# A conv-FFN behind an attention layer: whose queue carries the activation loads, and how far apart the weight pieces lie

**Trace summary.** One profiled execution on the slowest core, in us unless ns is written; L12 is line 12 of the kernel. 1 busy time (PEld: TensorE's weight loads), 2 busy tenths in 40 slices (PEclk: granted clock), 3 DMA queues, 4 the chain that ended last, 5 costly groups with the idle time before them and its releaser, 6 DMA issues.

```text
span 2373.9 us, 49325 instructions; the slowest of 8 cores (2360.2 to 2373.9 us)
## 1 busy us (share of the span) xinstructions
PE 2256.3 (95%) x15770; PEld 1288.3 (54%) x15770; DVE 1420.3 (60%) x2951; ACT 1081.8 (46%) x1650; POOL 985.4 (42%) x1579
## 2 busy tenths in 40 slices
PE   6889999999979999999999998996999999999998
PEld 2445555555546777777777774443444444444443
DVE  1367777777765455555555547775777445654462
ACT  3356666666674333333333335563555323442241
POOL 1133222332225566566656534543434334443433
PEclk9999999999988999999999999998999999999999
DMA  9977667775566365655643363999351322233112
GB/s 257 212 169 167 165 157 183 176 170 139 138 201 196 95 149 136 146 134 126 156 120 100 92 200 71 122 111 131 69 126 53 113 79 71 79 113 114 54 61 97
DMA packets 283485, 311.65 MB, mean 131 GB/s; under 512 B 108560, under 2 KB 231456, under 8 KB 281632
## 3 DMA queue, kind: packets, MB, share of 16 engines
q1 hardware_dynamic: 260768, 272.30, 42.5%
q0 software_dynamic: 22464, 36.18, 11.4%
HBM read 244.65 MB, written 112.47 MB: 150 GB/s over the span
## 4 chain that ended last, share of the span: by engine, by line
PE 83%; DMA 6%; DVE 4%; issue 3%; ACT 2%; SPq 2%; POOL 1%; DVEq 0%; ACTq 0%; POOLq 0%
PE psum_all L2102 24%; PE psum_all L2133 13%; PE psum_all L962 9%; PE psum_all L1663 9%; PE psum_all L1676 5%; PE psum_all L1726 5%; PE psum_all L1685 5%; PE psum_all L954 4%; PE psum_all L1672 2%; DMA t_h2b<-hx2T 2%; DMA t_wa<-w_ada 2%; DMA t_war<-w_ada 1%; PE psum_all L1044 1%; DVE t_hx L1132 1%; DVE t_rtmp L1193 1%
## 5 line engine op out<-in xcount | busy, mean ns | idle before, releaser
L2102 PE MATMUL psum_all<-t_h2b,t_wu 128*128 128x512 bf16 x2816 | 612.5, 380 | 18.0 <-DMA t_h2b<-hx2T 18.0
L2102 PEld LDWEIGHTS psum_all<-t_h2b,t_wu 128*128 128x128 bf16 x2816 | 276.0, 98 | 351.9 <-issue 22.1
L2154 ACT ACTIVATE t_ct<-psum_all,t_cv 128x512 f32<-128x512 f32 x352 | 271.4, 776 | 254.0 <-PE psum_all L2102 248.9
L2200 DVE SCALAR_TENSOR_TENSOR t_ct<-psum_all,t_cv,t_ct 128x512 f32<-128x512 f32 x352 | 260.1, 747 | 137.3 <-ACT t_ct L2154 137.3
L2207 DVE SCALAR_TENSOR_TENSOR t_ct<-psum_all,t_cv,t_ct 128x512 f32<-128x512 f32 x352 | 246.5, 743 | 0.0
L1663 PE MATMUL psum_all<-t_hx,t_wg 128*128 128x256 bf16 x1792 | 213.9, 273 | 0.0
L1783 ACT ACTIVATE t_th<-psum_all 128x512 f32<-128x512 f32 x128 | 76.4, 597 | 295.7 <-PE psum_all L1663 295.7
L962 PE MATMUL psum_all<-t_w1r,t_hx 128*128 128x512 bf16 x816 | 192.4, 380 | 10.2 <-DVE t_rtmp L1193 7.7
L1883 DVE SCALAR_TENSOR_TENSOR t_m<-t_th,psum_all 128x512 f32<-128x512 f32 x128 | 87.9, 687 | 167.7 <-PE psum_all L1676 167.5
L1663 PEld LDWEIGHTS psum_all<-t_hx,t_wg 128*128 128x128 bf16 x1792 | 174.1, 98 | 25.6
L790 ACT ACTIVATE t_PT<-t_T 128x512 bf16<-128x512 f32 (+1 forms) x192 | 114.9, 612 | 104.5 <-DVE t_T L1216 100.9
(11 more groups left out here) (192 smaller groups left out, 3810.1 us busy)
## 6 DMA issues: line engine op xcount, KB each, us to landing
t_xt<-x SPq DMA_DIRECT2D x61, 512.0 KB, 6.1
t_war<-w_ada SPq DMA_DIRECT2D x128, 128.0 KB, 3.7
x<-t_x SPq DMA_DIRECT2D x32, 512.0 KB, 6.1
t_h2b<-hx2T SPq DMA_DIRECT2D x16, 1024.0 KB, 11.7
t_x1b<-x SPq DMA_DIRECT2D x32, 512.0 KB, 4.4
y<-t_x SPq DMA_DIRECT2D x32, 512.0 KB, 2.9
t_hTlo<-hT_lo SPq DMA_DIRECT2D x8, 1408.0 KB, 10.5
hT_lo<-t_hTA SPq DMA_DIRECT2D x6, 1408.0 KB, 23.6
```

The lines of the kernel that those rows point to most:

```text
L2102: i = w.e.matmul(banks[RB[(N2 + u) % 6]][:, 0:FB], wu[:, k, part * 1408 + fp * 128:part * 1408 + (fp + 1) * 128], h2b_r[q % 2][:, k, :], s ...
L2154: w.e.activation(ct_all[:, F % 3, part, 0:FB], banks[RB[(N2 + u) % 6]][:, 0:FB], AF.Identity, scale=cw[:, fch, 2:3], bias=cbias[:, fch:fch ...
L2200: w.e.scalar_tensor_tensor(ct[:, 1:FB + 1], pu[:, 0:FB], cw[:, fch, 1:2], ct[:, 1:FB + 1], ALU.mult, ALU.add).then_inc(S5["v_c1"].sem, 1)
```

**Timings so far.**

| | before |
|---|---|
| median of three runs | 2383.45 us |
| profiled execution | 2375.41 us |
| its span, slowest core (core 4) | 2373.9 us |
| spans of the eight cores | 2360.2 to 2373.9 us |
| PE busy over the span | 95% |
| ACT busy over the span | 46% |
| mean granted TensorE clock, core 4 | 0.986 |

**Reference program.**

```python
def _conv_ffn(h, w_up, conv_w, conv_b, w_down):
    u = h @ w_up                                   # 4096 x 1024 @ 1024 x 5632
    n = u.shape[1]
    pad = CONV_W // 2
    up = jnp.pad(u, ((0, 0), (pad, pad), (0, 0)))
    u = sum(up[:, i:i + n] * conv_w[i] for i in range(CONV_W)) + conv_b
    a, val = jnp.split(u, 2, axis=-1)
    return (jax.nn.silu(a) * val) @ w_down         # 4096 x 2816 @ 2816 x 1024

x = x + g2 * _conv_ffn(_modulate(_rmsnorm(x, norm2_g), sh2, sc2), w_up, conv_w, conv_b, w_down)
return _rmsnorm(x, final_norm_g)
```

**Modification.** The function that loads a block of activations is renamed and, from pass 1 on, called by ScalarE behind the first step of the pass before, instead of by SyncE ahead of its store. The block of pass 0 stays on SyncE. The weight pieces are issued behind steps 12, 18, 24, ... 54 instead of 12, 17, 22, ... 47; their number and sizes stay (eight pieces: six of t_wu and two of t_wd). No wait inside the functions is altered.

```diff
             if j == NJ + 1:
                 w.wait_ge(S2["p_g"], 8 * 14)
-                sp5_load(w, 0)
+                h2b_load(w, 0)
...
-    def sp5_load(w, q):
+    def h2b_load(w, q):
         t0 = blk5(q) * FB
...
     def sp5(w):
         for q in range(NQ):
-            if q + 1 < NQ:
-                sp5_load(w, q + 1)
             g = q - NB5
             if q < NB5:
                 sp5_hst(w, q)
...
     def act5(w):
         for q in range(NQ):
             for F in range(11 * q, 11 * q + 11):
+                if F % 11 == 1 and q + 1 < NQ:
+                    h2b_load(w, q + 1)
                 act5_c0(w, F)
                 if F % 11 > 0:
                     act5_si(w, F - 1)
...
             if F < 4:
                 pool5_drain(w, F)
-            if 12 <= F < 52 and F % 5 == 2:
-                pool5_wu(w, F // 5 - 2)
+            if 12 <= F < 60 and F % 6 == 0:
+                pool5_wu(w, F // 6 - 2)
```

**Effect.** Change in run time: -0.49%.

The changed kernel took 2371.36 us against 2383.78 us of the kernel before, medians of six runs each; the ratio is 0.9951, with a 95% interval of 0.9936 to 0.9965. Every ratio in this document is of undisturbed runs alone; the medians and ranges are of all runs, and those of the first four experiments hold many executions in which the cores of one die had a lower granted clock than the others.

The account below looks back on a forecast made before the run. PE was taken to set the FFN's time, apart from one wait for a load. Removing it saves 18 us; up to 3 us of clock stands against 2 to 3 us of remaining wait: 2383.45 - 18 = about 2365 us, range 2359 to 2377.

Parts of the forecast that it names:

- The reason of the lateness: FFN, sixth block's load: 49.6 us behind a 35.1 us store and beside w_down; after the change inside its 32 us.
- The sum: Whole kernel: 2383.45 - 18 = about 2365 us, returned clock set against a remaining wait.
- the cores' own waits: FFN, PE waiting for the sixth block's load: removed from each core's span, slowest core about 2356 instead of 2373.9 us.
- up to 3 us of clock: After the wait, 880 matmuls took 192.9 us against 190 at full speed; up to 3 us come back.
- a remnant: 2 to 3 us for a wait left in the seventh pass or ACT held up by an issue.
- the seventh pass's load, forecast at 26 us: Load issued at about 1627 us, beside both w_down pieces: about 26 us at a third of 120 GB/s, fits narrowly.
- The feared other side: Issue into full queues blocks ACT, wait moves to the pass meeting both w_down pieces: about 2390 us; slower 0.08.

Follow-up runs that it names:

- the first four experiments: Against the kernel before: loads on ScalarE's queue alone 0.9962; wider spacing alone 0.9999; only two loads moved 0.9959; changed kernel with the tenth pass's load later 0.9937.

**Why the forecast held in its direction and a third of its gain was missing.**

**The main cause.** The kernel became 12.4 us faster (2383.78 to 2371.36, ratio 0.9951) because one load of activations, that of the sixth pass of the FFN, no longer makes TensorE wait. Before, TensorE waited for it 10.9 to 20.2 us, by core; after, it lands 17.3 to 26.9 us after its issue instead of 42.4 to 51.8 and nobody waits for it. The FFN became 9.9 us shorter on the mean of eight cores, and the waits account for it: 13.9 us less for loads (14.3 to 0.4), 4.3 us more in a new place (0.2 to 4.5), together 9.6. Behind the tenth pass every product with w_up and every one with w_down took 38.0 us a pass on every core of both kernels, so the whole difference lies in the first ten passes. The forecast was a gain of 18 us (2383.45 to 2365).

**The reason of the lateness: right; the queue removes the wait, the spacing alone only moves it.** The forecast named two reasons: the load stood behind a 1.4 MB store in SyncE's queue, and it shared the DMA engines with a piece of w_down. With the queue changed alone it landed in 19.9 to 31.7 us, beside that piece, and TensorE did not wait for it. With the spacing changed alone it landed in 21.8 to 29.6 us too, but the next load took up to 48.6 us, TensorE waited up to 16.2 us one pass later, and the ratio was 0.9999 (0.9977 to 1.0021). On that same chip and with the same wide spacing, this next load took 27.9 to 34.9 us once the loads were on ScalarE's queue. With only these two loads moved and nothing else changed the ratio was 0.9959 (0.9937 to 0.9981). So the queue carries the gain. What the wider spacing adds to it was too small to be told: TensorE did not wait in the sixth pass with the old spacing either. These four kernels ran on another chip than the one on which the kernels before and after were first profiled; the kernel before was timed there and gives the ratios, but its landings are known from the first chip only.

How queues share the engines is seen on core 4. From 1630 to 1645 us the changed kernel had a transfer under way in all three queues, and GpSimd's moved 782 packets, ScalarE's 685 and SyncE's 609. In the kernel before, with load and store in one queue, GpSimd's moved 1008 and SyncE's 1009. By the Trainium skill, "DMA: Bandwidth & Descriptors", section "Queues, rings and completion order", each DMA engine takes turns between the queue rows that have work, packet by packet; the trace agrees, as the numbers are near each other in both cases. The same page of the Trainium skill says in its section "Issuing engines are not separate DMA queues" that issuing from several engines saves only the sequencer's time. For the sum of all transfers no run here tests that, but for a single one on the critical path it does not hold here: with the queue changed alone, and on that other chip, this load landed 20 us sooner on the mean of eight cores (45.9 to 25.9), where its issue had held SyncE 6.8 us on the mean (4.6 to 10.3).

**The sum: one term missing.** The forecast took the cores' own waits from their spans (18 us), added up to 3 us of clock and took off 2 to 3 us for a remnant. The remnant it had in mind was small: the seventh pass's load, forecast at 26 us, took 29.2 to 35.8 us, but TensorE waited 2.0 and 1.5 us for it on two cores and not at all on six. What it left out is that moving all loads also moves that of the tenth pass, which had stood behind the store of the eighth and now runs beside it. That store went from 7.8 to 13.2 us to 13.6 to 18.4 us, the second half's products may not be written before it lands, and TensorE ran dry for 1.9 to 6.6 us. Its clock fell with it: on the slowest core 256 matmuls right after the wait took 58.2 us, where 55.3 is the pace of the undisturbed passes (176 in 37.99 us), so 2.9 us more. The clock that was to come back from the old wait was lost again behind the new one. With this one load issued five steps later, on the same chip as the changed kernel, the time fell from 2366.38 to 2361.64 us and the ratio to the kernel before from 0.9958 to 0.9928. A ratio of 0.9923 had been forecast (2365 of 2383.45): without the new wait the forecast sum is nearly met. The forecast range (2359 to 2377) had room for the new wait, but the wait itself had not been thought of. Moving that load is not all of it either: with the wide spacing and all loads left on SyncE's queue TensorE still waited up to 3.4 us in the ninth pass, on a chip on which the kernel before was not profiled.

**The feared other side: did not happen.** The worry was that an issue into full queues would hold ScalarE as it had held SyncE (8.7 us on core 4, 10.3 on core 1), so that the wait would only move on and the time rise to about 2390 us. In the changed kernel ScalarE's 15 issues took 0.37 to 0.39 us each, in the most crowded stretch too.

**What to carry to other kernels.**

A transfer that an engine waits for should not stand in a queue behind a large one that nobody waits for; look at the pair, not at the size of the late one. But count both directions: every other transfer of that line moves too, and one that had stood harmlessly behind a store now takes bandwidth from it. Before a whole line of issues is moved, list who waits for what each of them stood behind; here the gain needed two loads of fifteen, and one of the others cost 4.7 us.

**What was not expected of the hardware.**

- TensorE's wait is GpSimd's wait less a fixed buffer. GpSimd waited for the store 17.4, 15.3 and 12.6 us on three cores of the changed kernel and TensorE 6.6, 4.5 and 1.9 us: 10.7 to 10.8 us less each time, and so on the other five. By the code it is the slack of three t_ct buffers and six PSUM banks; below it a longer store costs nothing, as in the kernel before (8.9 us on core 4, and TensorE did not wait).
- The issue itself took long on SyncE right behind a large store: 8.7 us for a load behind the store on core 4 before and 10.3 on core 1, 5.7 us for two loads of x1 on core 4 after; on ScalarE's queue, with nothing of its own ahead, 0.37 us. The cause of the long issue was not tried.
- On one of the chips TensorE lost clock without any wait. In the chain of the kernel with the queue changed alone, core 4, products with w_up (L2100) and with w_down (L2131) alternate:

```profile
1815.17 37.99 PE psum_all L2131 x176
1853.15 40.68 PE psum_all L2100 x176
1893.83 37.99 PE psum_all L2131 x176
1931.82 40.68 PE psum_all L2100 x176
```

Every up-projection of this core took 2.7 us more than the down-projection of as many matmuls, at a granted clock of 0.97 over the 100 us from 1800. In the kernels of all four experiments on that chip it differed by pairs of cores and by pass, from 38.0 to 40.7 us, on cores whose down-projections all took 38.0; on the other chips all took 37.99 us. It may be why the ratios of that chip are wide. Its cause stays open.
